# Level products on four quadrants in two banks, and the output gate's slots moved into the heads

## The chip, the cores and the metric

The kernel runs on the eight cores of one Trainium2 chip. Cores 0 to 3 each own a 128-row tile of a 512-row prompt, core 4 a 32-row sample, and cores 5 to 7 repeat core 4; no core waits for another. The metric is the device time of the slowest core, in microseconds (us).

## The reference

One layer of a hybrid encoder, everything in fp32. Cut to what matters here:

```python
mod = silu(c) @ ada_w + ada_b                      # -> shift, scale, gate
h = rms_norm(x, norm_w) * (1 + scale) + shift
z = h @ w_in                                       # q|k|v of A, gates, beta, decay, q, k, v of B, merge gates m_a, m_b
# branch A, per head: gated delta rule in blocks of 64 rows
m = where(strict, (k * beta) @ k.T * decay, 0)     # 64 x 64
t_inv = inverse(m + eye)
u = t_inv @ (v * beta); w = t_inv @ (k * beta * exp(G))
# over the blocks: v_new = u - w @ s;  o = (q * exp(G)) @ s + a @ v_new;  s = s * g_last + kg.T @ v_new
# branch B: band attention with an additive bias
merged = sigmoid(m_a) * (o_A @ w_proj_a) + sigmoid(m_b) * (o_B @ w_proj_b)
y = x + gate * (merged @ w_out)
```

## The kernel before

**Weight slots.** Each core streams all weights from HBM in 576 slots of 256 KB. `weight_slots` writes down their order. A slot is a product of one 128x512 piece of weights. The kinds are `unit` (q, k, v of one head of branch A over all 512 rows; a k or v slot is cut into four places on TensorE, a q slot is one), `own` (blocks 0 to 13 of 16 slots, for the core's own 128 rows: gates of A, eight merge gates 2 to 9, then q and gate of branch B), `kv` (64 slots of four places, k and v of branch B), `gate` (4 blocks of 16, the third column group of `ada_w`), `proj_a`, `proj_b` and `out`. Before the slots there is a stage that computes shift and scale from `ada_w` (L1801); behind the units of the eight heads come own 10 and 11, then the kv window, then the tail of `proj_b` and `out`.

**Splitting.** All slots but `gate` are computed in three fp32r products of a high and a low part (L1816 for own, kv, proj and out, L1835 to L1840 for units). ScalarE makes the high part (L513, `split_hi`), GpSimd or VectorE the low one (L520, `split_lo`); `low_turns` gives GpSimd 9 of 12 in the heads and 7 of 12 in the window. `gate` slots are used as they land, as plain fp32, by one matmul of 128x32 weights each (L1811), slot k on column group k % 4 of the array; a matmul of fp32 is two passes in the trace.

**Landing ring.** SyncE issues the loads in order into six buffers (`raw`, slot n into n % 6) until the window's end. Load n waits until slot n - 6 is out of its buffer: for a split slot that is its low part, for a gate slot it is the matmul itself (semaphore `used`). `split_ends` says, for each slot n, which later slots are split at TensorE's slot n: three ahead in the heads, two in the window. On ScalarE, VectorE and GpSimd these splits stand in the program ahead of the other work of that place.

**Places and steps.** A place is a quarter of a unit or kv slot, or one slot of the others: about 0.7 us of TensorE. A head has 56 places (`GRID`). The table `STEP` gives each step of branch A a place counted from its head's start, up to 124, so the steps of two heads overlap. Every engine walks the places in order and does its splits, then the steps of the place. The steps named later, with places in a head's 56: `nat0` and `grow` on TensorE at 37 (the transpose of k, and the sums of decay L1516, which read `gbc`, shown as tile `kn`), `gbc` on GpSimd at 36 (L1327), `k_evac` on ScalarE at 37, `q_turn` on TensorE at 74 (18 of the next 56), `intra` at 78 (22), `w` at 77 (21) and `u` at 81 (25), with their evacuations by ScalarE, `qT` at 77, `cin0` at 22, `w` at 79.

**Levels.** The inverse of `m + eye` is built for the four tiles t of 128 rows, two blocks c of 64 rows in each, by five levels: X = mask(Mn' Sm) (`level_x`, L1555, mask on VectorE L974), Tm = Sm' (`level_t`, L1539, into bank NAT, evacuated by ScalarE, L591; for level 0 made by GpSimd, L1338 and L1339), Sm = Sm - Tm' X (`level_y`, L1569, subtraction on VectorE L982). Each product is eight 64x64 matmuls, the blocks c = 0 and 1 on two diagonal quadrants of the array. Places: x0 53, y0 55, t0 and x1 57, y1 59, and so on to y4 71.

**PSUM.** Own blocks 0 to 11 take banks 2 and 3 in turn, 12 and 13 bank NAT (4). Gate block c takes NAT; behind each block VectorE copies the four partial rows (L1148), a matmul with ones sums and spreads them over 128 rows (L1727, `gate_spread`), and VectorE adds them to the bias (L1156).

## Time and profile before

| | before |
|---|---|
| time, median of 3 runs | 1113.78 us (1110.22 to 1200.2) |
| profiled execution, own time | 1105.75 us |
| its span, slowest core (4) | 1104.0 us (cores: 1088.1 to 1104.0) |
| TensorE busy | 986.5 us, 89% |
| VectorE, ScalarE, GpSimd busy | 500.3, 458.9, 557.0 us |
| loaded from HBM | 197.2 MB |

The profile divides the span into slices and stages, lists groups of instructions with their mean time and the idle time ahead of them, and gives a timeline of single instructions. "PE" is TensorE, "PEld" its weight loads, "DVE" VectorE, "ACT" ScalarE, "POOL" GpSimd, "SP" SyncE. A row of the timeline gives a start, a duration that includes the latency of the array, so neighbours overlap, and in brackets the idle time ahead and who ended it; what a matmul costs TensorE is the distance from its start to the next one's. The stage of shift and scale ends at about 150 us, the units and own 0 to 9 run to about 655 us, the window follows to about 970 us, and the tail ends at 1104 us.

### The profile page before, as it was taken

The numbers are of one execution on the slowest core, as the hardware profiler recorded it, in microseconds if no ns is written. First come the engines' busy times: TensorE is split into PE (matmuls) and PEld (weight loads), VectorE is DVE, ScalarE is ACT, GpSimd is POOL, SyncE is SP. The second block draws the span as 40 slices with busy tenths as digits, with TensorE's granted clock in tenths as the row PEclk, the third lists the DMA queues.
The fourth block names the chain that finished last, engine by engine and source line by source line (L and its number), as shares of the span: only waits on it lengthen the run. The fifth ranks groups of instructions, "written<-read, shape, count | busy, mean of one in ns | idle before, by whom it ended". The sixth has DMA issues, their size and how long they took to land.

```text
span 1104.0 us, 16746 instructions; the slowest of 8 cores (1088.1 to 1104.0 us)
## 1 busy us (share of the span) xinstructions
PE 986.5 (89%) x6264; PEld 705.6 (64%) x6264; DVE 500.3 (45%) x891; ACT 458.9 (42%) x999; POOL 557.0 (50%) x529
## 2 busy tenths in 40 slices
PE   1686758999999999999999998999998997998876
PEld 0222135778787878878787876886555654786644
DVE  1012264545546354454546366336411116538966
ACT  1231123636354455445454556353312113446663
POOL 2002254866667585857667588467412126633221
PEclk9998968999999999999999999999999999999999
DMA  9899923554546555545555467666765556578996
GB/s 252 253 322 285 329 74 96 158 142 125 158 125 159 143 135 134 154 124 134 149 134 156 126 186 217 169 189 198 183 213 156 173 169 190 145 212 246 265 304 198
DMA packets 137605, 200.97 MB, mean 182 GB/s; under 512 B 11293, under 2 KB 63766, under 8 KB 136884
## 3 DMA queue, kind: packets, MB, share of 16 engines
q1 hardware_dynamic: 129024, 184.59, 58.6%
q10 hardware_dynamic: 8052, 14.66, 4.4%
q0 software_dynamic: 448, 0.65, 0.5%
q8 instruction: 50, 0.82, 0.3%
q14 instruction: 31, 0.25, 0.1%
HBM read 197.20 MB, written 2.66 MB: 181 GB/s over the span
## 4 chain that ended last, share of the span: by engine, by line
PE 63%; DMA 16%; DVE 8%; POOL 6%; issue 4%; ACT 2%; SPq 1%; ACTq 0%; POOLq 0%; DVEq 0%
PE ps L1816 26%; PE ps L1840 15%; DMA wide_raw<-in_ada_w 9%; POOL wlo L520 3%; PE ps L1801 2%; DMA gA<-in_w_out 2%; DMA raw<-in_w_in 2%; PE ps L1492 2%; PE ps L1811 2%; PE ps L1539 2%; DVE wlo L520 2%; PE ps L1569 2%; PE ps L1835 2%; PE ps L1555 2%; PE ps L1629 1%
## 5 line engine op out<-in xcount | busy, mean ns | idle before, releaser
L520 POOL TENSOR_TENSOR wlo<-raw,whi 128x512 fp32r<-128x512 f32 x213 | 290.4, 1374 | 256.7 <-ACT whi L513 256.3
L1816 PE MATMUL ps<-whi,H 128*128 128x512 f32 x892 | 325.7, 413 | 22.2 <-POOL wlo L520 7.2
L513 ACT ACTIVATE whi<-raw 128x512 fp32r<-128x512 f32 x340 | 207.9, 631 | 215.7 <-DMA raw<-in_w_in 117.1
L1816 PEld LDWEIGHTS ps<-whi,H 128*128 128x128 f32 x892 | 168.7, 189 | 90.7 <-issue 25.7
L520 DVE TENSOR_TENSOR wlo<-raw,whi 128x512 fp32r<-128x512 f32 x127 | 112.0, 887 | 182.7 <-ACT whi L513 182.0
L1816 PE MATMUL ps<-wlo,H 128*128 128x512 f32 x446 | 176.0, 395 | 0.0
L1840 PE MATMUL ps<-H,whi 128*128 128x512 f32 x352 | 119.2, 420 | 0.0
L520 POOL TENSOR_TENSOR Ol<-raw,Oh 128x512 fp32r<-128x512 f32 x69 | 93.3, 1361 | 43.6 <-ACT Oh L513 43.5
L1801 PE MATMUL ps<-wide_raw,cz 128*32 128x512 f32 x256 | 70.7, 719 | 47.0 <-DMA wide_raw<-in_ada_w 45.4
L1816 PEld LDWEIGHTS ps<-wlo,H 128*128 128x128 f32 x446 | 84.8, 190 | 12.4 <-issue 0.7
L1460 POOL TENSOR_TENSOR H<-xT,H 128x512 fp32r<-128x512 f32 x16 | 23.3, 1471 | 122.3 <-ACT H L819 122.3
L1840 PE MATMUL ps<-H,wlo 128*128 128x512 f32 x176 | 70.4, 400 | 0.0
L1840 PEld LDWEIGHTS ps<-H,whi 128*128 128x128 f32 x352 | 62.6, 194 | 11.8
L513 ACT ACTIVATE Oh<-raw 128x512 fp32r<-128x512 f32 x96 | 58.6, 633 | 24.8 <-DMA raw<-in_w_in 15.1
L1801 PEld LDWEIGHTS ps<-wide_raw,cz 128*32 128x32 f32 x256 | 10.6, 117 | 88.5 <-DMA wide_raw<-in_ada_w 77.8
L1816 PE MATMUL ps<-Oh,H 128*128 128x512 f32 x132 | 54.0, 422 | 0.6 <-POOL Ol L520 0.6
L1840 PE MATMUL ps<-H,Oh 128*128 128x512 f32 x160 | 53.6, 416 | 0.0
L1008 DVE TENSOR_TENSOR Vn<-U,ps 64x128 f32<-64x128 f32 x64 | 18.2, 284 | 57.2 <-PE ps L1616 56.9
L1811 PE MATMUL ps<-raw,cz 128*32 128x512 f32 x128 | 36.9, 604 | 3.5 <-DVE kB L1156 3.5
L1016 DVE SCALAR_TENSOR_TENSOR St<-St,glb,ps 128x128 f32<-128x128 f32 x64 | 22.1, 345 | 38.2 <-PE ps L1629 37.9
L1840 PEld LDWEIGHTS ps<-H,wlo 128*128 128x128 f32 x176 | 34.0, 193 | 8.0
L591 ACT COPY Tm<-ps 128x256 f32<-128x256 f32 x32 | 11.9, 373 | 65.0 <-PE ps L1539 65.0
(301 smaller groups left out, 1630.7 us busy)
## 6 DMA issues: line engine op xcount, KB each, us to landing
raw<-in_w_in SPq DMA_DIRECT2D x384, 256.0 KB, 3.3
wide_raw<-in_ada_w SPq DMA_DIRECT2D x64, 512.0 KB, 9.4
raw<-in_ada_w SPq DMA_DIRECT2D x64, 256.0 KB, 3.7
raw<-in_w_out SPq DMA_DIRECT2D x40, 256.0 KB, 7.6
raw<-in_w_proj_a SPq DMA_DIRECT2D x24, 256.0 KB, 5.1
raw<-in_w_proj_b SPq DMA_DIRECT2D x20, 256.0 KB, 4.7
sig<-in_x ACTq DMA_DIRECT2D x4, 1024.0 KB, 12.0
gA<-in_w_out SPq DMA_DIRECT2D x12, 256.0 KB, 7.4
```

What stands on the lines that cost most here:

```text
L513: act.activation(by_block(part(n, 0)), by_block(landing(n)), ACT.Copy).then_inc(s["hi"], 1)
L520: eng.tensor_tensor(by_block(part(n, 1)), by_block(landing(n)), by_block(part(n, 0)).bitcast(F32), ALU.subtract).then_inc(s[sem], 1)
L1016: stt(S, S, glb[:, n % 2, h, t:t + 1], ps[:, STA, P:2 * P], ALU.mult, ALU.add).then_inc(s["ss_new"], 1)
L1460: pool.tensor_tensor(Hl[:, k, :], xT[:, k, :], Hh[:, k, :].bitcast(F32), ALU.subtract).then_inc(s["h_lo"], 1)
L1492: return pe.transpose(out, in_, eye[0:k, 0:k])
L1539: ins = mm(ps[r, b, t * CH:(t + 1) * CH], src[r, t, :], eye[r, r], start=True, stop=True)
L1555: ins = mm(ps[r, LEV, t * CH:(t + 1) * CH], Mn[r, t, :], Sm[r, t, :], start=True, stop=True)
L1569: ins = mm(ps[r, LEV, (T + t) * CH:(T + t + 1) * CH], Tm[r, t, :], X[r, t, :], start=True, stop=True)
L1801: ins = mm(ps[32 * j:32 * j + 32, 2 * (c % 2) + half, :], cz[:, k, :], wide_raw[:, m % ADA_RING, half * SLOT:(half + 1) * SLOT], start=k = ...
L1811: mm(ps[32 * j:32 * j + 32, NAT, :], cz[:, k, :], landing(n), start=k < 4, stop=k >= KT - 4).then_inc(s["used"], 1)
L1816: ins = mm(out, x, part(n, low), start=first and m == 0, stop=final and m == 2)
L1840: ins = mm(ps[:, ui % 2, :], part(n, low)[:, w], x[:, k, :], start=k == 0 and m == 0, stop=k == KT - 1 and m == 2)
```

## The change

The slots are put in another order. In each head 12 own slots and 8 gate slots stand where 20 own slots stood: the gates in two groups of four, at places 16 to 19 and 34 to 37 of a head's 56. Own blocks 6 to 9 (four merge gates) move behind own 13 into the window, where the gates stood. Gate slots now all add up in bank 3, one row of 32 for each block c (the column of `cz` is shifted by c); the rows are copied once, behind the last gate (`gate_rows`), and picked apart and spread in the tail (`gate_pick`, `gate_spread` at `SPREAD` + 6c + 2). Own 0 to 5 share bank 2, so each of them waits for the evacuation of the one before.

The lookahead of splits counts split slots only, and a slot whose buffer is held by a gate slot is split, in program order, behind that gate.

`level_x` and the transpose of Sm are issued together, 16 matmuls on all four quadrants into banks NAT and LEV; level 0 has its transpose too. VectorE masks X and then copies Tm, ahead of one signal; ScalarE's and GpSimd's work on Tm is gone. `level_y` and `w` use the four quadrants too, and `w` is evacuated by three copies for two. In `STEP` vn1 to vn3 and their neighbours move by a place or two.

```diff
+OWN_ORDER = (0, 1, 2, 3, 4, 5, 10, 11, 12, 13, 6, 7, 8, 9)
+
+
+def own_bank(b):
+
+    return 2 if b < 6 or b == 10 else 3 if b == 11 else 4
...
     slots = []
-    fill = [slot for b in range(10) for slot in block("own", b)]
+    own = [slot for b in OWN_ORDER[:6] for slot in block("own", b)]
+    gates = [slot for c in range(4) for slot in block("gate", c)]
     for h in range(HEADS):
-        slots += mixed([("unit", h, u, c) for u in range(3) for c in range(4)], fill, [2] * 8 + [1] * 4)
+        fill = []
+        for kind in "oooo" "gggg" "oo" "gggg" "oooooo":
+            fill.append((own if kind == "o" else gates).pop(0))
+        slots += mixed([("unit", h, u, c) for u in range(3) for c in range(4)], fill, [2, 2, 4, 0, 2, 4, 0, 2] + [1] * 4)
     slots += block("own", 10) + block("own", 11)
-    fill = block("own", 12) + block("own", 13)
-    for c in range(4):
-        fill += block("gate", c)
+    fill = [slot for b in OWN_ORDER[8:] for slot in block("own", b)]
     for j in range(4):
         fill += block("proj_a", j, HEADS)
     counts = [2] * 52 + [1] * 8 + [0] * 4
...
-        while end < len(SLOTS) and end <= n + LEAD[PLACES[n]] and PART_BEFORE[end] < n:
+        while end < len(SLOTS) and sum(SPLIT[n + 1:end + 1]) <= LEAD[PLACES[n]] and PART_BEFORE[end] < n and (LAND_BEFORE[end] < n or SPLIT[LAND_BEFORE[end]]):
...
-            def lt_evac(n):
-                def go(h):
-                    act.wait_ge(s["lt_ps"], 4 * h + n + 1)
-                    act.copy(Tm[:, :, :], tiles(NAT, CH)).then_inc(s["lt"], 1)
-                return go
-
             def w_evac(h):
                 act.wait_ge(s["w_ps"], h + 1)
-                act.copy(wq[:, 0:N - CH], ps[:, NAT, 0:N - CH])
-                act.copy(wq[:, N + CH:N + P], ps[:, NAT, N - CH:N]).then_inc(s["w_sb"], 1)
+                w = wq[:, 0:N].rearrange("p (t c n) -> p c t n", c=2, n=CH)
+                act.copy(w[:, 0, :, :], tiles(NAT, CH))
+                act.copy(w[:, 1, 0:T - 1, :], tiles(LEV, CH)[:, 0:T - 1, :])
+                act.copy(wq[:, N + CH:N + P], tiles(LEV, CH)[:, T - 1, :]).then_inc(s["w_sb"], 1)
...
                     dve.wait_ge(s["lx_ps"], 5 * h + n + 1)
-                    dve.tensor_tensor(X[:, :, :], tiles(LEV, CH), const(LEVEL2 + n // 2, n % 2 * CH, CH), ALU.mult).then_inc(s["lx"], 1)
+                    mask = con[:, LEVEL2 + n // 2, n % 2 * CH:(n % 2 + 1) * CH].unsqueeze(1).unsqueeze(1).to_broadcast([P, 2, 2, CH])
+                    dve.tensor_tensor(halves(X), level(0), mask, ALU.mult)
+                    dve.tensor_copy(halves(Tm), level(2 * P)).then_inc(s["lx"], 1)
...
-            def gate_row(c):
-                def go():
-                    dve.wait_ge(s["used"], LAST_SLOT["gate", c] + 1)
+            def gate_rows():
+                dve.wait_ge(s["used"], LAST_SLOT["gate", 3] + 1)
+                dve.tensor_copy(mrow[:, :], bank(3)).then_inc(s["gate_row"], 1)
+
+            def gate_pick(c):
+                def go():
                     if c:
                         dve.wait_ge(s["gate_ps"], c)
-                    dve.tensor_copy(mrow[:, :], ps[:, NAT, :]).then_inc(s["gate_row"], 1)
+                    dve.tensor_copy(pick[:, :], con[:, PAIR, CH + c:CH + c + 1].to_broadcast([P, P])).then_inc(s["gate_pick"], 1)
...
-            steps += [(end_of("gate", c), gate_row(c)) for c in range(4)] + [(end_of("gate", c) + 4, gate_add(c)) for c in range(4)]
+            steps.append((end_of("gate", 3), gate_rows))
+            steps += [(SPREAD + 6 * c, gate_pick(c)) for c in range(4)] + [(SPREAD + 6 * c + 4, gate_add(c)) for c in range(4)]
...
+            def four_quadrants(at, left, right, back=False):
+
+                for i in range(2):
+                    for t, c in ((i, 0), (2 + i, 0), (2 + i, 1), (i, 1)):
+                        k = c if t < 2 or not back else 1 - c
+                        o = c if t < 2 or back else 1 - c
+                        r = slice(k * CH, (k + 1) * CH)
+                        ins = mm(ps[o * CH:(o + 1) * CH, NAT + t // 2, at + i * CH:at + (i + 1) * CH], left[r, t, :], right(r, t), start=True, stop=True)
...
-                    for t in range(T):
-                        for c in range(2):
-                            r = slice(c * CH, (c + 1) * CH)
-                            ins = mm(ps[r, LEV, t * CH:(t + 1) * CH], Mn[r, t, :], Sm[r, t, :], start=True, stop=True)
-                    ins.then_inc(s["lx_ps"], 1)
+                    four_quadrants(0, Mn, lambda r, t: Sm[r, t, :])
+                    four_quadrants(2 * P, Sm, lambda r, t: eye[r, r]).then_inc(s["lx_ps"], 1)
                 return go
             def level_y(n):
                 def go(h):
                     pe.wait_ge(s["lx"], 5 * h + n + 1)
-                    if n == 0:
-                        pe.wait_ge(s["tm0"], h + 1)
-                    else:
-                        pe.wait_ge(s["lt"], 4 * h + n)
-                    for t in range(T):
-                        for c in range(2):
-                            r = slice(c * CH, (c + 1) * CH)
-                            ins = mm(ps[r, LEV, (T + t) * CH:(T + t + 1) * CH], Tm[r, t, :], X[r, t, :], start=True, stop=True)
-                    ins.then_inc(s["ly_ps"], 1)
-                return go
-
-            def level_t(n):
-                def go(h):
-                    pe.wait_ge(s["ly"], 5 * h + n + 1)
-                    turn_stack(Sm, NAT).then_inc(s["lt_ps"], 1)
+                    four_quadrants(P, Tm, lambda r, t: X[r, t, :], back=True).then_inc(s["ly_ps"], 1)
                 return go
             def w_rows(h):
                 pe.wait_ge(s["ly"], 5 * h + 5)
                 pe.wait_ge(s["kbg"], h + 1)
                 for t in range(T):
-                    ins = mm(ps[:, NAT, t * P:(t + 1) * P], kbg[:, t, :], Sb[:, t, :], start=True, stop=True)
+                    for c, f in ((0, 0), (1, 1), (0, 1), (1, 0)):
+                        r, o = slice(c * CH, (c + 1) * CH), slice(f * CH, (f + 1) * CH)
+                        ins = mm(ps[o, NAT + c, t * CH:(t + 1) * CH], kbg[r, t, o], Sb[r, t, r], start=True, stop=True)
...
             def gate_slot(n, c, k):
                 if k == 0 and c == 0:
-                    pe.wait_ge(s["own_free"], 14)
-                if k == 0 and c:
-                    pe.wait_ge(s["gate_sb"], c)
+                    pe.wait_ge(s["ada_row"], 8)
                 j = k % 4
-                mm(ps[32 * j:32 * j + 32, NAT, :], cz[:, k, :], landing(n), start=k < 4, stop=k >= KT - 4).then_inc(s["used"], 1)
+                mm(ps[32 * j:32 * j + 32, 3, :], cz[:, k, 3 - c:35 - c], landing(n), start=c == 0 and k < 4, stop=c == 3 and k >= KT - 4,
+                   skip_group_check=True).then_inc(s["used"], 1)
...
-                if k == 0 and 2 <= b < 12:
-                    pe.wait_ge(s["own_free"], b - 1)
-                if k == 0 and b == 12:
+                if k == 0 and b == 11:
+                    pe.wait_ge(s["gate_row"], 1)
+                elif k == 0 and b == 12:
                     pe.wait_ge(s["u_sb"], HEADS)
-                if k == 0 and b == 13:
-                    pe.wait_ge(s["own_free"], 13)
+                elif k == 0 and b:
+                    pe.wait_ge(s["own_free"], OWN_ORDER.index(b))
                 if b == 0:
                     pe.wait_ge(s["h_lo"], k + 1)
-                three(ps[:, 2 + b % 2 if b < 12 else NAT, :], Hh[:, k, OWN], Hl[:, k, OWN], n, k == 0, k == KT - 1).then_inc(s["used"], 1)
+                three(ps[:, own_bank(b), :], Hh[:, k, OWN], Hl[:, k, OWN], n, k == 0, k == KT - 1).then_inc(s["used"], 1)
```

Around the second group of gates and `grow` TensorE's rows of the change are these (raw,cz is a gate slot, Vn,kg the step sb1, con,aT is nat0, con,kn is grow; H,Oh and H,whi are units):

```order
L1616 MATMUL ps<-St,wq 128x128
L1841 MATMUL ps<-H,Oh 128x512 x2
L1841 MATMUL ps<-H,Ol 128x512
L1811 MATMUL ps<-raw,cz 32x512
L1629 MATMUL ps<-Vn,kg 128x128
L1811 MATMUL ps<-raw,cz 32x512 x3
L1500 MATMUL ps<-con,aT 128x128 x4
L1524 MATMUL ps<-con,kn 128x64 x4
```

Behind the group come nat0 and grow at once; the group itself is cut in 1 and 3 by the step sb1, as the first group of each head is cut in 3 and 1 by q_turn.

On GpSimd the stretch from q_norms (stq) to gbc (kn<-con,gg) of one head was this, with nine low parts:

```order
L1359 TENSOR_TENSOR stq<-stq,eG 128x1
L520 TENSOR_TENSOR wlo<-raw,whi 128x512 x3
L520 TENSOR_TENSOR Ol<-raw,Oh 128x512 x2
L520 TENSOR_TENSOR wlo<-raw,whi 128x512 x3
L520 TENSOR_TENSOR Ol<-raw,Oh 128x512
L1327 TENSOR_TENSOR kn<-con,gg 128x512
```

and is this in the change, with five:

```order
L1367 TENSOR_TENSOR stq<-stq,eG 128x1
L534 TENSOR_TENSOR wlo<-raw,whi 128x512
L534 TENSOR_TENSOR Ol<-raw,Oh 128x512 x2
L534 TENSOR_TENSOR wlo<-raw,whi 128x512 x2
L1340 TENSOR_TENSOR kn<-con,gg 128x512
```

The last `wlo` ahead of gbc belongs to the own slot at place 46, six slots behind the first gate of the second group. It lands in that gate's buffer.

TensorE's rows of one level were these (con,Sm is the transpose, Sm,Mn is x, X,Tm is y):

```order
L1539 MATMUL ps<-con,Sm 64x64 x8
L1555 MATMUL ps<-Sm,Mn 64x64 x8
L1840 MATMUL ps<-H,whi 128x512 x2
L1840 MATMUL ps<-H,wlo 128x512
L1840 MATMUL ps<-H,whi 128x512 x2
L1840 MATMUL ps<-H,wlo 128x512
L1569 MATMUL ps<-X,Tm 64x64 x8
```

and are these in the change:

```order
L1558 MATMUL ps<-Sm,Mn 64x64 x8
L1558 MATMUL ps<-con,Sm 64x64 x8
L1841 MATMUL ps<-H,whi 128x512 x2
L1841 MATMUL ps<-H,wlo 128x512
L1841 MATMUL ps<-H,whi 128x512 x2
L1841 MATMUL ps<-H,wlo 128x512
L1558 MATMUL ps<-X,Tm 64x64 x8
```

The number of matmuls of a level is the same (and eight more in level 0); they stand on other quadrants, and the distance from x to y is the same two places.

## Rows read from the trace of the kernel before

**Rows 1.** Windows: busy us of each engine, granted clock (PEclk), DMA share, GB/s
```profile
394.00:457.00 63.00, 62.85 (x547) 50.92 (x546) 31.65 (x69) 31.84 (x80) 42.90 (x43) 1.00 0.53 142
...
1000.00:1104.00 104.00, 81.79 (x356) 60.04 (x355) 78.33 (x113) 59.52 (x106) 22.43 (x16) 1.00 0.86 254
```

**Rows 2.** Timeline of TensorE in a head: start, us, line, out<-in, count
```profile
407.04 0.40 PE L1840 MATMUL ps<-H,wlo 128*128 128x512 f32 x1
407.36 0.68 PE L1539 MATMUL ps<-con,Sm 64*64 64x64 f32 x16
407.88 0.63 PE L1555 MATMUL ps<-Sm,Mn 64*64 64x64 f32 x16
408.44 0.73 PE L1840 MATMUL ps<-H,whi 128*128 128x512 f32 x2
...
410.26 0.68 PE L1569 MATMUL ps<-X,Tm 64*64 64x64 f32 x16
410.87 0.50 PE L1816 MATMUL ps<-whi,H 128*128 128x512 f32 x1
```

**Rows 3.** Timeline of TensorE in the window, around single and grouped gates
```profile
805.42 1.02 PE L1811 MATMUL ps<-raw,cz 128*32 128x512 f32 x2 [1.74 <-DVE kB L1156]
806.37 0.50 PE L1816 MATMUL ps<-whi,H 128*128 128x512 f32 x1
...
808.77 0.39 PE L1816 MATMUL ps<-wlo,H 128*128 128x512 f32 x1
809.00 0.39 PE L1816 MATMUL ps<-whi,H 128*128 128x512 f32 x1
809.32 1.06 PE L1811 MATMUL ps<-raw,cz 128*32 128x512 f32 x6
810.31 0.50 PE L1816 MATMUL ps<-whi,H 128*128 128x512 f32 x1
```

**Rows 4.** Timeline of all engines in a head, from a split to grow
```profile
442.93 0.63 ACT L513 ACTIVATE Oh<-raw 128x512 fp32r<-128x512 f32 x1 [2.60 <-PE ps L1840]
...
443.64 1.29 POOL L520 TENSOR_TENSOR Ol<-raw,Oh 128x512 fp32r<-128x512 f32 x1 [1.05 <-ACT Oh L513]
...
444.89 1.04 POOL L1327 TENSOR_TENSOR kn<-con,gg 128x512 f32<-128x512 f32 x1
...
445.87 0.60 PE L1492 MATMUL ps<-con,aT 128*128 128x128 f32 x4
...
446.30 1.00 PE L1516 MATMUL ps<-con,kn 128*128 128x64 f32 x8
```

**Rows 5.** Timeline: a gate pair and the load that waited for its buffer
```profile
825.57 1.05 PE L1811 MATMUL ps<-raw,cz 128*32 128x512 f32 x4
826.65 0.80 SPq L492 DMA_DIRECT2D raw<-in_ada_w  x2
```

**Rows 6.** Loads into raw issued from 420 to 450 us
```profile
DMA to landing us min/median/max: 2.6/3.0/3.7
```

**Rows 7.** Timeline of the window: a wait of TensorE, and the clock behind it
```profile
919.73 0.47 PE L1816 MATMUL ps<-whi,H 128*128 128x512 f32 x1 [4.17 <-DVE kB L1064]
```

**Rows 8.** Windows of the same place, TensorE alone: busy us, granted clock, DMA
```profile
916.00:920.00 4.00, 0.27 (x1) 1.00 0.95 295
920.00:924.00 4.00, 4.00 (x12) 0.57 0.52 174
924.00:928.00 4.00, 3.17 (x13) 1.00 0.41 124
```

**Rows 9.** Timeline of VectorE in level 2 of a head
```profile
415.97 0.41 DVE L974 TENSOR_TENSOR X<-ps,con 128x256 f32<-128x256 f32 x1
416.30 0.68 DVE L992 TENSOR_TENSOR vb<-ps,beta 128x512 f32<-128x512 f32 x1
```

**Rows 10.** Timeline of TensorE, the y product of that level
```profile
416.56 0.68 PE L1569 MATMUL ps<-X,Tm 64*64 64x64 f32 x16
```

**Rows 11.** Groups of instructions: the copy of Tm, busy us, mean ns, idle
```profile
L591 ACT COPY Tm<-ps 128x256 f32<-128x256 f32 x32 | 11.9, 373 | 65.0 <-PE ps L1539 65.0
```

**Rows 12.** Timeline of ScalarE in a head: the evacuation of q
```profile
429.77 0.27 ACT L614 COPY qnT<-ps 128x128 f32<-128x128 f32 x1 [2.43 <-PE ps L1492]
```

More of the change, by code:

```diff
@@ L78, in weight_slots @@
     counts = [2] * 52 + [1] * 8 + [0] * 4
-    for c in range(4):
-        end = 24 + 8 * c
-        counts[end] -= 1
-        counts[end + 1] += 1
     slots += mixed([slot for b in range(4) for slot in block("kv", b)], fill, counts) + fill
@@ L133 @@
         PART_BEFORE.append(-1)
-        PLACES.append(4)
+        PLACES.append(6)
         continue
-    count = 8 if at > WINDOW_END else 6 if what == "unit" or (what == "own" and b < 12) else 4
+    count = 8 if at > WINDOW_END else 6 if what == "unit" or (what == "own" and own_bank(b) < 4) else 4
     turn = sum(SPLIT[:at]) % count
@@ L236, in constants @@
     out[BLOCK] = same
-    out[PAIR] = -1.0 * ((r % CH // 2 == c % CH // 2) & (r % CH > c % CH))
+    out[PAIR] = np.where(c < CH, -1.0 * ((r % CH // 2 == c % CH // 2) & (r % CH > c % CH)), r % 32 == c - CH)
     out[ROWS_A] = (r < CH) & (c >= 0)
@@ L419, in const, with level, halves @@
             return con[:, n, lo:lo + width].unsqueeze(1).to_broadcast([P, T, width])
+        def level(at):
+            return ps[:, NAT:NAT + 2, at:at + P].rearrange("p b (t n) -> p b t n", n=CH)
+        def halves(buf):
+            return buf[:, :, :].rearrange("p (b t) n -> p b t n", b=2)
         def col(buf, n):
@@ L642, in _ @@
                           ("cin1", cin_evac(1)), ("exp1", conv_tanh(1)), ("cin2", cin_evac(2)), ("exp2", conv_tanh(2))]
-            for n in range(5):
-                if n < 4:
-                    head_steps.append((f"lt{n}", lt_evac(n)))
             head_steps += [("w", w_evac), ("u", u_evac), ("q_evac", q_evac), ("q_scaled", q_scaled), ("qT", qT_evac), ("load", state_load), ("o6", o_evac(6)), ("o7", o_evac(7)),
@@ L985, in go @@
                         r = slice(c * CH, (c + 1) * CH)
[L986 removed]
+                        ins = dve.tensor_tensor(Sb[r, :, r].rearrange("p (b t) n -> p b t n", b=2), halves(Sm)[r], level(P)[r], ALU.subtract)
                     ins.then_inc(s["ly"], 1)
@@ L1725, in go @@
                 def go():
-                    pe.wait_ge(s["gate_row"], c + 1)
-                    mm(bank(NAT), ones[:, :], mrow[:, :], start=True, stop=True).then_inc(s["gate_ps"], 1)
+                    pe.wait_ge(s["gate_pick"], c + 1)
+                    if c:
+                        pe.wait_ge(s["gate_sb"], c)
+                    else:
+                        pe.wait_ge(s["mrg_a"], 3)
+                    mm(bank(NAT), pick[:, :], mrow[:, :], start=True, stop=True).then_inc(s["gate_ps"], 1)
                 return go
-            steps += [(end_of("gate", c) + 3, gate_spread(c)) for c in range(4)]
+            steps += [(SPREAD + 6 * c + 2, gate_spread(c)) for c in range(4)]
             def merged_turn(j):
```

51 lines of the change are left out of this document (22 added, 29 removed), and 16 rows, old and new, of the table STEP.

## Prediction

> **What bounds the kernel now.** I read the windows of the profile first. In a stretch as long as one head TensorE is busy 62.85 of 63.00 us at full granted clock, while ScalarE and VectorE are at half and GpSimd at 43 us [rows 1]. So in the heads the order on TensorE is the time: whatever it no longer computes is gained, and whatever it waits is lost. In the last 104 us it is busy 82 us, with the DMA share at 0.86 [rows 1]: there the loads are the limit, and a microsecond more of TensorE mostly disappears. Then I read the timeline of TensorE for what one slot, one gate group and one level cost, from start to start, and last the way of one weight slot through the engines, because the change alters who frees a landing buffer.
>
> **Prices on TensorE.** A pass over 512 columns costs 0.23 us (808.77 to 809.00), so an own slot or a quarter of a unit 0.69. Three gate slots in a row cost 809.32 to 810.31, 0.99 us, and one alone 0.95 (805.42 to 806.37): gates on different column groups run together, the block costs what one costs. It starts 0.09 late (809.00 + 0.23), so 1.08 a block [rows 3]. A transpose and x take 1.08 us together, 0.52 of it for the first eight matmuls, and y takes 0.61 [rows 2].
>
> **Levels: gain.** On two quadrants eight matmuls cost 0.52. No row shows four quadrants at work. The bounds are 0.26 for eight (all four at once, as the gates' column groups are) and 0.52 (no more than two at once). I take 0.26, since a third gate added nothing to the block. Then transpose and x fall by 0.52 at four levels (level 0 has a transpose more, which eats its gain), y by 0.26 at five: 3.4 us per head. The smaller gain in w I leave at nothing, with one more copy on ScalarE.
>
> **Slots in the heads: small gain.** Eight own slots go, 8 x 0.69 = 5.5 us. The gates do not come as two blocks: the order shows q_turn and sb1 inside the groups, so they are four blocks, 4 x 1.08 = 4.3 (three in the first head). That is 1.2 us per head. Together 4.6 us per head, 38 us over eight.
>
> **grow: loss.** At the first gate slot of the second group (place 34), count from its start. Its buffer is free when it has been used: in the window SyncE issued the next load 1.08 us after a gate block's start (825.57 to 826.65) [rows 5]. The load that takes the buffer is the own slot of place 46; a load needs 2.6 us at least [rows 6], so it is there at 3.7. Its split stands on ScalarE ahead of k_evac and, as the order shows, on GpSimd ahead of gbc. From ScalarE's start of a split to the end of gbc the trace has 442.93 to 445.93, 3.0 us: 0.63, 1.29 and 1.04 with their handovers [rows 4]. gbc is there at 6.8. TensorE meanwhile does the single gate 0.95, sb1 about 0.2 (half of nat0's four matmuls, 0.43), the three gates 1.08 and nat0 0.5 [rows 3, 4], and stands at grow at 2.75. It waits 4.0 us, in each head. Before, gbc ended 0.4 us ahead of grow (445.93 against 446.30), and no load in front of it hung on something that TensorE had just done. Everything behind grow is held, units included, since TensorE keeps its order. With the median load of 3.0 it is 4.4.
>
> **Clock: loss.** There is a wait of that length in the window: 4.17 us [rows 7]. Full clock was granted up to 920 us, then 0.57 in the next 4 us, and full again [rows 8]: 1.7 us of work lost to the 1.2 GHz level. I add 1.7 for each head. Bounds: nothing, and 1.7.
>
> **Smaller losses.** (a) Level 2: X ended 0.18 us ahead of y (415.97 + 0.41, 416.56) [rows 9, 10]. The copy of Tm, 0.37 us on ScalarE [rows 11], now lies between on VectorE, and TensorE arrives 0.52 earlier: 0.8 us with the hand-over. The other levels had more room; I take none from them. (b) The first group has the same hook. Two splits hang on its gates and stand on ScalarE ahead of qT. The second load is issued at about 1.5, lands at 4.5 to 5.2 [rows 6], 0.63 for its split and twice 0.27 for qT [rows 4, 12]: intra can start at 5.7 to 6.4. TensorE reaches it at about 5.0 (0.99, q_turn 0.2, 1.04, three quarters 2.07, w 0.7). I take 1.1. (c) u waits for w's copies, which stand behind cin0, and cin0 for a unit that ends two places later than it did: 0 to 1, I take 0.5. (d) Own 0 to 5 in one bank: six evacuations of about 1 us once alternated between banks, and some are hidden by a unit; 0.4 per head. Together 2.8 us.
>
> **Sum of the heads.** Per head -4.6 + 4.0 + 1.7 + 2.8 = +3.9 us, times 8 less the block that head 0 saves: +30 us.
>
> **Window.** 64 own slots come, +44.2. By the order the gates stood there in 35 blocks: -37.8. The four spreads leave, each priced like a single gate with its gap: -4.2. They go to the tail, where the loads cover them; without that cover they cost the 4.2 again. The waits of gates for VectorE's addition go, 1.7 us for the one shown [rows 3], and I allow about 1 more. GpSimd gets some 37 of the 64 new splits, at 1.3 us 48 us more over 200, which it has room for. Net about -2 us. The 4.17 us wait stays: TensorE waited there for VectorE's evacuation of a kv block, which the change does not touch.
>
> **Total.** +28 us on the profiled execution's own 1105.75 gives 1133.8. The median shown is 1113.78, 0.7% above that execution, so I scale: 1142 us, 2.5% slower.
>
> **Rivals.**
> - *The quadrants add nothing.* For it: the rows show two at once at most, and 32 passes in 1.08 us could be the pace at which TensorE takes small matmuls. Against: three gates cost no more than one. Time: 27 us more, 1169. The Trainium skill says in "TensorE: Matmul & The Clock Gate", section "Wait — 56ns, not 53.3ns?", that start to start never falls below about 25 ns however small a matmul is. By an estimate from that figure the 32 passes of transpose and x would take 0.8 us for my 0.52, and the total would come to about 1157; the 0.52 us for 16 passes is 33 ns each and agrees with that rule or with mine.
> - *The wait at grow is partly hidden or the clock stays up.* Less clock loss and no small losses leave 8 x (4.0 - 4.6) = -5 and -3 for head 0 and window: 1106. For the middle between it and my sum, 1120 to 1130, speaks that the small losses are my weakest terms. It decides for "within 2%".
> - *Faster: the hook is not there.* If no split that hangs on a gate stands in front of gbc, 4.0 and 1.7 go; with half of the small losses the heads give -27, with the window -29, in all 1085. The durations leave it no room, since use and load alone take 3.7 us and TensorE is at grow after 2.75, so it decides only if the program's order on ScalarE or GpSimd is other than I read it.
> - *The window gets slower.* With own slots in one bank each block waits for its evacuation by ScalarE; six blocks at 1 us. A unit of 2.8 us lies between two blocks, so I give it little: 1148.
>
> **How the numbers follow.** My forecast (wait at grow with lost clock, quadrants at work) 0.55, of which about a quarter falls within 2%. Quadrants idle 0.13, all slower. Partly hidden 0.20, within 2%. Hook absent 0.09, faster. Window 0.03, slower. About 2% is what a measurement of this kernel can tell from no change: 1092 to 1136 is "same". Faster 0.09, same 0.34, slower 0.57. The range goes from the partly hidden case, 1106, to the idle quadrants, 1168.
>
> **What would show it.** In the profile after: TensorE's waits list L1524 (grow) with GpSimd's kn, eight times near 4 us, and half clock behind each; SyncE waits for the gates of the heads. If grow doesn't wait, my main term is wrong. The eight matmuls of y should take about 0.35 us from start to start, for 0.61. Gate blocks in the heads should cost 0.95 to 1.0 whether one or three. The head's period should be 66 to 67 us for 63, and the window should be as long as it was, within 4 us.

## The result, and the profile after

The changed kernel takes 1152.15 us (median of 4 executions) against 1112.0 us: ratio 1.0388, 95% interval 1.0332 to 1.0445, so 3.9% slower. Ratios leave out executions in which the cores of a die show a lower granted clock and a longer time (among them one of the four of the kernel before, 1200.2 us, and two of four with gbc early), so they differ a little from what the medians give. The forecast was 1142 us and 2.5% slower. The profiled execution took 1152.1 us, its slowest core 1150.3; that is 46 us more than the one before, where the forecast had 28. The sign, the wait at grow and the size of the heads' loss came as forecast; the sum of the heads did so in part because terms missed in opposite directions, and behind the heads the sign was wrong.

First the waits of TensorE on core 2 (line, releaser, us in total, times, longest):

```profile
PE ps L1524 <- POOL kn L1340: 32.2, 8, 4.5
PE ps L1817 <- POOL wlo L534: 21.9, 14, 3.1
...
PE ps L1600 <- ACT wq L625: 5.7, 6, 2.0
```

L1524 is grow: eight waits, one per head, 4.0 us each in the mean, and 32.3 us in all in the mean over the eight cores (30.0 to 34.2). The chain of the forecast stands in the timeline of all engines around one of them (start, busy us, engine, line, out<-in, count, idle before and its releaser):

```profile
465.06 1.05 PE L1811 MATMUL ps<-raw,cz 128*32 128x512 f32 x2
466.03 0.49 PE L1629 MATMUL ps<-Vn,kg 128*128 128x128 f32 x2
466.13 8.01 SPq L506 DMA_DIRECT2D raw<-in_w_in  x8
466.45 1.06 PE L1811 MATMUL ps<-raw,cz 128*32 128x512 f32 x6
467.44 0.66 PE L1500 MATMUL ps<-con,aT 128*128 128x128 f32 x4
469.59 0.63 ACT L527 ACTIVATE whi<-raw 128x512 fp32r<-128x512 f32 x1 [6.47 <-DMA raw<-in_w_in]
...
470.30 1.26 POOL L534 TENSOR_TENSOR wlo<-raw,whi 128x512 fp32r<-128x512 f32 x1 [5.82 <-ACT whi L527]
...
471.52 1.04 POOL L1340 TENSOR_TENSOR kn<-con,gg 128x512 f32<-128x512 f32 x1
472.61 1.97 PE L1524 MATMUL ps<-con,kn 128*128 128x64 f32 x8 [4.51 <-POOL kn L1340]
```

Read it from the first gate (465.06). SyncE issues the load 1.07 us later, at 466.13, as in [rows 5] (1.08). ScalarE's split starts when it has landed, 4.53 us after the gate where the forecast had 3.7; GpSimd's split and gbc follow, and grow starts at 7.55, forecast 6.8. TensorE stood there from 468.10. Then the clock of the same place (stretch, busy us of PE, PEld, DVE, ACT, POOL, granted clock, DMA share, GB/s):

```profile
470.00:471.00 1.00, 0.00 (x0) 0.00 (x0) 0.00 (x0) 1.00 (x8) 0.70 (x1) 0.91 1.01 231
471.00:472.00 1.00, 0.00 (x0) 0.00 (x0) 0.00 (x0) 1.00 (x4) 1.00 (x2) 0.50 0.97 308
...
476.00:477.00 1.00, 1.00 (x4) 0.85 (x4) 0.57 (x3) 0.00 (x0) 0.00 (x0) 0.50 0.00 0
477.00:478.00 1.00, 1.00 (x4) 0.79 (x3) 0.18 (x2) 0.79 (x4) 0.00 (x0) 0.68 0.00 0
```

The clock is already at 1.2 GHz before grow starts, and stays there until about 477.6. From 472.61 that is 5.0 us of work at half speed, so 2.5 us lost, where the forecast read 1.7 from [rows 8].

The levels, on TensorE of the same core:

```profile
430.14 0.46 PE L1558 MATMUL ps<-X,Tm 64*64 64x64 f32 x16
430.53 0.73 PE L1841 MATMUL ps<-H,whi 128*128 128x512 f32 x2
...
432.12 0.46 PE L1558 MATMUL ps<-Sm,Mn 64*64 64x64 f32 x16
432.40 0.41 PE L1558 MATMUL ps<-con,Sm 64*64 64x64 f32 x16
432.75 0.73 PE L1841 MATMUL ps<-H,whi 128*128 128x512 f32 x2
```

x takes 0.28 us from start to start, x with the transpose 0.63 (432.12 to 432.75) where [rows 2] had 1.08, and y 0.39 where they had 0.61. Whether four quadrants are the reason is tried below. The gates of the first group:

```profile
449.00 1.06 PE L1811 MATMUL ps<-raw,cz 128*32 128x512 f32 x6
449.99 0.33 PE L1500 MATMUL ps<-con,qn 128*128 128x128 f32 x1
450.16 0.27 PE L1500 MATMUL ps<-con,qg 128*128 128x128 f32 x1
450.36 1.05 PE L1811 MATMUL ps<-raw,cz 128*32 128x512 f32 x2
451.33 0.73 PE L1841 MATMUL ps<-H,whi 128*128 128x512 f32 x2
```

Three gates cost 0.99, one 0.97, and q_turn between them 0.37. A stretch as long as one head on this core, and the last 104 us, as in [rows 1]:

```profile
403.30:468.20 64.90, 60.51 (x554) 44.16 (x554) 28.41 (x66) 24.76 (x64) 32.70 (x34) 0.95 0.47 133
1046.00:1150.00 104.00, 87.20 (x381) 64.07 (x380) 82.15 (x122) 59.36 (x107) 23.57 (x17) 1.00 0.87 258
```

The first has 64.9 us, 4.4 of them idle. The 63.0 us of [rows 1] are no head: in the kernel before grow starts every 61.3 us on every core (59.8 once, in the first head). In the changed kernel the distances are 61.3 to 67.1 us, but for the third, which is 68.0 to 73.0 us on the eight cores. There TensorE waits a second time, and the clock falls a second time (core 4, timeline, and one stretch with the columns as above):

```profile
354.05 1.64 DVE L1058 TENSOR_TENSOR gA<-gA,rows 128x512 f32<-128x512 f32 x1
...
356.00 0.80 PE L1616 MATMUL ps<-St,wq 128*128 128x128 f32 x2 [2.33 <-DVE St L1024]
...
356.00:360.00 4.00, 4.00 (x43) 3.66 (x44) 2.31 (x4) 0.63 (x1) 2.50 (x2) 0.50 0.39 113
```

VectorE works on an own block (gA, L1054 and L1058, 352.23 to 355.69) ahead of the state that TensorE waits for. The forecast had no such term.

Over all eight cores the difference adds up. The heads run from the first start of a unit's matmul to the last; "lost to the clock" is half of TensorE's busy time in stretches at 1.2 GHz; "work" is what is left when that and the idle time are taken off. Every figure is worked out from all records of a profiled execution and is a mean over its cores; there is one such execution for each kernel, so the figures have no interval.

| kernel | heads | idle | lost to the clock | work | behind the heads |
|---|---|---|---|---|---|
| before | 502.0 | 16.9 | 6.7 | 478.4 | 450.1 |
| after | 534.2 | 52.0 | 29.7 | 452.5 | 462.1 |
| levels alone | 482.5 | 17.0 | 8.3 | 457.2 | 449.5 |
| levels on two quadrants | 508.3 | 16.1 | 7.9 | 484.3 | 450.0 |
| slots alone | 553.4 | 51.0 | 28.4 | 474.0 | 460.7 |
| gbc early | 507.3 | 39.6 | 14.3 | 453.4 | 460.6 |
| splits behind the gates | 502.5 | 36.9 | 11.6 | 454.0 | 461.3 |
| the same, norms and qT early | 485.2 | 25.4 | 6.4 | 453.4 | 462.0 |
| the same, kn late, LEAD 3, share 5 | 478.7 | 20.7 | 4.6 | 453.4 | 450.1 |

The changed kernel does 25.9 us less work in the heads and pays 35.1 of idle time and 23.0 of clock for it: +32.2. Behind the heads it loses 12.0, of which the records put 9.1 before the end of the window and 2.9 behind. The 9.1 of the window are 6.0 more idle time and 5.1 more lost to the clock, less 2.0 of work; in the tail work grows by 3.8 and little is covered. The other 3.3 lie ahead of the heads; every kernel tried here starts them at 145 to 148 us in the mean, the kernel before at 143.3. Why is open.

### The profile page after: what moved, and what is told of

It is laid out like the page before. It is cut to its first block, busy times and chain, and to the rows that moved or that the text cites. A ratio compares the mean times of both kernels' runs of the same rounds, so it can differ in the third digit from the quotient of the medians.

```text
span 1150.3 us, 17346 instructions; the slowest of 8 cores (1135.5 to 1150.3 us)
## 1 busy us (share of the span) xinstructions
PE 990.0 (86%) x6584; PEld 699.7 (61%) x6584; DVE 512.6 (45%) x941; ACT 455.1 (40%) x975; POOL 537.4 (47%) x503
## 4 chain that ended last, share of the span: by engine, by line
PE 59%; DMA 17%; DVE 9%; POOL 7%; issue 4%; ACT 3%; SPq 0%; ACTq 0%; POOLq 0%; DVEq 0%
PE ps L1817 24%; PE ps L1841 15%; DMA wide_raw<-in_ada_w 9%; DMA raw<-in_w_in 5%; PE ps L1558 3%; POOL wlo L534 3%; PE ps L1803 2%; PE ps L1500 2%; DMA raw<-in_w_out 2%; DVE H L534 2%; PE ps L1836 2%; DVE wlo L534 2%; PE ps L1616 1%; PE ps L1629 1%; PE ps L1811 1%
## 5 line engine op out<-in xcount | busy, mean ns | idle before, releaser
L527 ACT ACTIVATE whi<-raw 128x512 fp32r<-128x512 f32 x362 | 224.1, 632 | 305.7 <-DMA raw<-in_w_in 158.2
L534 DVE TENSOR_TENSOR wlo<-raw,whi 128x512 fp32r<-128x512 f32 x146 | 132.3, 912 | 181.6 <-ACT whi L527 181.6
L1841 PE MATMUL ps<-H,whi 128*128 128x512 f32 x448 | 164.8, 451 | 0.0
L534 POOL TENSOR_TENSOR Ol<-raw,Oh 128x512 fp32r<-128x512 f32 x55 | 75.5, 1379 | 66.3 <-ACT Oh L527 66.1
L1841 PEld LDWEIGHTS ps<-H,whi 128*128 128x128 f32 x448 | 84.3, 210 | 21.6 <-issue 6.7
L1841 PE MATMUL ps<-H,wlo 128*128 128x512 f32 x224 | 94.7, 423 | 0.0
L1841 PEld LDWEIGHTS ps<-H,wlo 128*128 128x128 f32 x224 | 46.3, 207 | 11.4
L1524 PE MATMUL ps<-con,kn 128*128 128x64 f32 x64 | 15.8, 428 | 32.2 <-POOL kn L1340 32.2
L1524 PEld LDWEIGHTS ps<-con,kn 128*128 128x128 f32 x64 | 14.3, 328 | 34.1 <-POOL kn L1340 34.1
L982 DVE TENSOR_TENSOR X<-ps,con 128x256 f32<-128x256 f32 x40 | 16.9, 422 | 35.9 <-PE ps L1558 35.8
```

What stands on the lines that cost most here:

```text
L527: act.activation(by_block(part(n, 0)), by_block(landing(n)), ACT.Copy).then_inc(s["hi"], 1)
L534: eng.tensor_tensor(by_block(part(n, 1)), by_block(landing(n)), by_block(part(n, 0)).bitcast(F32), ALU.subtract).then_inc(s[sem], 1)
L1524: ins = mm(ps[:, LEV, t * CH:(t + 1) * CH], gbc[:, t, :], con[:, STACK_A, 0:CH], start=True, stop=True)
L1841: ins = mm(ps[:, ui % 2, :], part(n, low)[:, w], x[:, k, :], start=k == 0 and m == 0, stop=k == KT - 1 and m == 2)
```

## Experiments: the two parts apart

**The levels alone.** The kernel before with the new level products and w, their masks and copies, and nothing of the slots (`four_quadrants`, `level_mask` and `w_rows` as in the diff above; `own_bank` and `OWN_ORDER` absent).

> The kernel before with the level products of the change alone (four quadrants in two banks, Tm copied by VectorE, w in four quadrants); gates stay in the window, own slots where they were. My theory: 3.4 us per head gained on TensorE (transpose and x 1.08 to 0.56 at four levels, y 0.61 to 0.35 at five), 27 us in all; the trace after shows no wait at level 2, so little is given back: ratio to the kernel before 0.975 to 0.981, about 1087. Rival A (the chain through VectorE is the limit at the levels, since two VectorE operations now stand between x and y): TensorE waits at L1577 or L1590 for 1 us or more per head and the gain is half: 1100. Rival B (the quadrants gain nothing over the heads): 1112.

Measured: 1083.42 us, ratio 0.9788 (0.9729 to 0.9847). Work falls by 21.2, idle time stays (16.9 to 17.0). No rival holds: the copy on VectorE costs next to nothing (in the heads TensorE waits 2.2 us for Tm, mean over the cores, where it waited 1.9 for Tm and Sm). The place where I had expected a loss, level 2, looks like this in one head (core 4, all engines):

```profile
406.18 0.46 PE L1546 MATMUL ps<-Sm,Mn 64*64 64x64 f32 x16
...
407.38 0.41 DVE L975 TENSOR_TENSOR X<-ps,con 128x256 f32<-128x256 f32 x1
...
407.71 0.41 DVE L976 COPY Tm<-ps 128x256 f32<-128x256 f32 x1
...
408.40 0.46 PE L1546 MATMUL ps<-X,Tm 64*64 64x64 f32 x16
```

X starts 1.20 us after the pair of x and transpose, where the head of [rows 9] had 2.08 (the pair at 413.89, x itself at 414.41): there VectorE worked without a pause from a split of 1.75 us (411.63) to X. Tm is ready at 408.12, 0.28 us ahead of y. Why 21.2 and not 27? Over all cores x with the transpose saves 0.45 (1.08 to 0.63) and not 0.52, and y 0.22 (0.61 to 0.39) and not 0.26: 8 x (4 x 0.45 + 5 x 0.22) = 23.2. Level 0 neither gains nor loses (0.61 to 0.63, with the transpose added), and w, which the forecast left at nothing, saves 0.18 a head (0.81 to 0.63). From grow to grow on core 4 that is 61.1 us of work before and 58.1 now, 3.0 a head for 3.4 forecast. The column of the heads has less than 8 x 3.0 since levels 2 to 4 of the last head stand behind its units.

**The slots alone.**

```diff
-    four_quadrants(0, Mn, lambda r, t: Sm[r, t, :])
-    four_quadrants(2 * P, Sm, lambda r, t: eye[r, r]).then_inc(s["lx_ps"], 1)
+    (level_x, level_y and level_t of the kernel before, Tm copied by ScalarE)
```

> The changed kernel with the old level products (two quadrants in one bank, transposes of their own, Tm copied by ScalarE); own and gate slots as changed. My theory (the two parts add up): the wait at grow stays 4.0 us in each head, and the 27 us of the levels come back: ratio near 1.06, about 1179. Rival (the changed levels also cost something that hides their gain, such as waits at intra or the level chain): 1152 to 1165. If grow waits less than 2 us here, the hook on the gate is not the whole cause.

Measured: 1171.78 us, ratio 1.057 (1.0533 to 1.0607). The product of the two parts, 0.9788 x 1.057 = 1.035, meets the 1.0388 of both within the intervals, so they add up, and all of the loss belongs to the slots (waits of TensorE, core 5):

```profile
PE ps L1528 <- POOL kn L1339: 32.3, 8, 5.2
PE ps L1831 <- POOL wlo L527: 21.1, 14, 3.1
```

**The same level products on two quadrants.**

```diff
-                        k = c if t < 2 or not back else 1 - c
-                        o = c if t < 2 or back else 1 - c
+                        k = o = c
```

> The kernel with the level products alone (ratio 0.979 to the kernel before), but each product of the levels stays on its own half (k = o = c), so the same 64 x 64 matmuls, in the same two banks and with the same waits and copies, use two quadrants of the array instead of four. w keeps its four. My theory (the gain is that four quadrants work at once): eight matmuls take 0.52 to 0.61 us again instead of 0.35, x with the transpose 1.08 instead of 0.62, and the time is back at 1105 to 1110 (ratio 0.995 to 1.0). Rival A (the gain came from the two banks or from the copy on VectorE instead of ScalarE): the time stays at 1083 to 1088. Rival B (w alone, or fewer steps): half of it, 1095.

Measured: 1115.01 us, ratio 1.006 (1.0035 to 1.0084). TensorE's timeline shows the old price with everything else as in the levels alone:

```profile
404.21 0.73 PE L1545 MATMUL ps<-Sm,Mn 64*64 64x64 f32 x16
404.72 0.68 PE L1545 MATMUL ps<-con,Sm 64*64 64x64 f32 x16
```

0.51 us from start to start, for 0.28. Between the two kernels work differs by 484.3 - 457.2 = 27.1 us, so the gain is the quadrants themselves; neither the banks nor the copy on VectorE gives anything. Without them the new form costs 5.9 us of work, mostly the transpose added at level 0 (about 0.5 in each head, 4 us in all).

## Experiments: the wait at grow

**gbc early.**

```diff
-        "gbc": 36, "k_norms": 40, "q_norms": 70, "o_norms": 119, "masks": 43,
+        "gbc": 33, "k_norms": 40, "q_norms": 70, "o_norms": 119, "masks": 43,
```

> The changed kernel with one number moved: gbc on GpSimd at place 33 instead of 36, so ahead of the split of the own slot of place 46, whose landing buffer is freed by the gate of place 34. My theory (TensorE waits at grow because gbc stands behind a split that hangs on a gate just used): the 4.0 us wait at L1524 goes in all eight heads, and with it the stretch of half clock behind it. The trace after shows that stretch 6.8 us long at 0.50, so about 2.8 us of work lost per head: 8 x (4.0 + 2.8) = 54 us off 1152, about 1098, ratio to the kernel before near 0.987. k_evac still stands behind ScalarE's split of the same slot, so up to 1 us per head may come back as a wait at knT (L1534): then 1106. Rival A (the low clock of the changed kernel has nothing to do with the wait): only the wait goes, 8 x 4.0 = 32 us: 1120. Rival B (the late load itself holds TensorE, wherever gbc stands): TensorE waits for the split of place 46 instead, and the time stays at 1145 to 1152.

Measured: 1122.05 and 1123.14 us, which is 1.012 of the 1109.44 beside them; two executions give no interval. One number in a table takes back about 30 us. grow waits once, 1.4 us on core 7. But the time is not the 1098 I expected (core 7):

```profile
PE ps L1629 <- DVE Vn L1016: 17.9, 11, 2.3
...
PE ps L1524 <- POOL kn L1340: 1.4, 1, 1.4
```

The timeline of one such wait, on core 7, shows who holds it:

```profile
515.71 1.29 POOL L534 TENSOR_TENSOR wlo<-raw,whi 128x512 fp32r<-128x512 f32 x1 [0.74 <-ACT whi L527]
...
517.36 1.57 POOL L1351 TENSOR_TENSOR stk<-stk,mhalf 128x4 f32<-128x4 f32 x1
...
519.67 0.69 DVE L959 TENSOR_TENSOR kn<-ps,stk 128x512 f32<-128x512 f32 x1 [1.62 <-POOL stk L1361]
...
520.39 0.29 DVE L1016 TENSOR_TENSOR Vn<-U,ps 64x128 f32<-64x128 f32 x1
...
520.74 0.49 PE L1629 MATMUL ps<-Vn,kg 128*128 128x128 f32 x2 [2.02 <-DVE Vn L1016]
```

The splits that hang on the gates also stand ahead of the norms on GpSimd; kn on VectorE waits for the norms, and Vn, whose product TensorE had ended by 517.31, stands behind kn. The wait is half as long and shows at another line. The clock at that place stays up (two stretches of core 7):

```profile
520.00:524.00 4.00, 3.26 (x19) 2.80 (x19) 1.57 (x6) 1.60 (x4) 1.20 (x3) 1.00 0.21 57
524.00:528.00 4.00, 4.00 (x41) 3.38 (x40) 3.60 (x7) 3.39 (x7) 3.77 (x3) 1.00 0.24 70
```

Over all cores idle time fell by 12.4 us and the clock's loss by 15.4: more came back through the clock than through the wait. Rival A is out, and so is B: TensorE's waits for low parts in the heads come to 0.1 us, mean over the cores.

**The splits behind the gates.**

```diff
-... and (LAND_BEFORE[end] < n or SPLIT[LAND_BEFORE[end]]):
+... and (LAND_BEFORE[end] < n and SPLIT[n] or SPLIT[LAND_BEFORE[end]]):
```

> The changed kernel with one more condition in split_ends: a split whose landing buffer a gate frees is issued only at a slot that is no gate, so the splits of places 46 and 47 stand at place 38, behind gbc (36) and k_evac (37), instead of 46 ahead of both. In the run with gbc early (1122 us) the wait at grow went, but TensorE waited 2.0 us per head at L1629 for Vn, because VectorE stood at kn, kn at GpSimd's norms, and these behind the two splits. My theory: the wait at grow goes here too; k_evac is earlier now, but GpSimd has both splits (2 x 1.3 us) ahead of k_norms, so the wait for Vn stays at 1.5 to 3 us per head: 1120 to 1130. Rival: norms were late because of k_evac alone; then both waits go and the time is about 1100.

Measured: 1124.95 us, ratio 1.0147 (1.0099 to 1.0194), as the theory had it; the wait for Vn is 18.3 us in 12 pieces on core 3, 16.5 in the mean over the cores (17.9 with gbc early). With k_evac ahead of the splits the norms are as late, so it is GpSimd's order that makes them so.

**Norms and qT ahead of them too.**

```diff
-        "gbc": 36, "k_norms": 40, ...
+        "gbc": 36, "k_norms": 37, ...
-        "q_scaled": 72, "qT": 77, ...
+        "q_scaled": 72, "qT": 75, ...
```

> As the run before, with k_norms on GpSimd at 37 instead of 40 (ahead of both splits) and qT on ScalarE at 75 instead of 77 (ahead of the splits of the first group). My theory: no chain in the head stands behind a split that hangs on a gate just used; waits at grow, for Vn and at intra all go, and no half clock is left in the heads. The heads then give the 3.4 us per head of the levels and the 1.2 of the slots: 8 x -4.6 = -37 against the kernel before, less 6 to 12 us that the window is slower: 1080 to 1088, ratio 0.972 to 0.98. Rival A (the splits of 46 and 47 come too late now, since GpSimd starts them after the norms): TensorE waits at places 46 to 48 for wlo, 1 to 3 us per head: 1095 to 1105. Rival B (other losses of the slots part that I have not seen): over 1110.

Measured: 1104.27 us, ratio 0.997 (0.9941 to 0.9999). From 1.0388 that is some 46 us: so much of the changed kernel's time was the hook, with the clock that it cost. The waits at intra are gone (3.3 us in the changed kernel, mean over the cores). Still I missed by 20. The heads are 16.8 us shorter than before, not 37: the slots gain 3.8 us of work over the levels alone, not 9.6, and TensorE still waits 9.1 us for Vn, which VectorE holds though the norms are there by 444 (core 4):

```profile
443.79 0.20 POOL L1361 TENSOR_TENSOR stk<-stk,egl 128x4 f32<-128x4 f32 x1
...
445.87 1.17 DVE L534 TENSOR_TENSOR Ol<-raw,Oh 128x512 fp32r<-128x512 f32 x1 [1.34 <-ACT Oh L527]
...
446.95 0.68 DVE L959 TENSOR_TENSOR kn<-ps,stk 128x512 f32<-128x512 f32 x1
447.66 0.29 DVE L1016 TENSOR_TENSOR Vn<-U,ps 64x128 f32<-64x128 f32 x1
...
448.01 0.49 PE L1629 MATMUL ps<-Vn,kg 128*128 128x128 f32 x2 [0.86 <-DVE Vn L1016]
```

And the 12 us behind the heads stay whole (462.0).

## Experiments: behind the heads

In the window after (core 4) TensorE waits 16.2 us in 11 pieces for GpSimd's wlo, before 4.6 in 5. The longest, on core 2, in the timeline of all engines:

```profile
823.68 0.63 ACT L527 ACTIVATE whi<-raw 128x512 fp32r<-128x512 f32 x1 [3.58 <-PE ps L1817]
...
824.40 1.67 POOL L1402 TENSOR_TENSOR kB<-kB,shared 128x512 f32<-128x512 f32 x1 [0.49 <-DVE kB L1093]
825.03 0.63 ACT L527 ACTIVATE whi<-raw 128x512 fp32r<-128x512 f32 x1 [0.71 <-PE ps L1817]
...
826.24 0.85 POOL L1426 TENSOR_TENSOR shared<-kmask,Bp 128x256 f32<-128x256 f32 x1
827.05 0.72 POOL L1427 TENSOR_TENSOR shared<-kmask,Bp 128x256 f32<-128x256 f32 x1
827.73 2.49 POOL L534 TENSOR_TENSOR wlo<-raw,whi 128x512 fp32r<-128x512 f32 x2
829.05 0.67 PE L1817 MATMUL ps<-whi,H 128*128 128x512 f32 x1 [3.10 <-POOL wlo L534]
```

GpSimd does the cache addition and the spread of the bias, 3.4 us, ahead of a split whose high part is long there. In the mean over the cores these waits grow from 5.8 to 16.7 us. My reading: in the kernel before many slots of that part were gates, which need no split, and such a block of GpSimd was covered; own slots in their place are not. GpSimd was idle a third of the window all the same (204 busy us in 310 on core 2).

**A smaller share for GpSimd.**

```diff
-POOL_SHARE = [9, 7, 2]
+POOL_SHARE = [9, 5, 2]
```

> The changed kernel with GpSimd's share of the splits in the window at 5 of 12 instead of 7 of 12; heads and tail unchanged. In the window after, TensorE waits about 16 us in all at L1817 for GpSimd's wlo, against 5 before. Theory 1 (GpSimd has too many splits there, with 64 new ones in the window, and the steps of the attention between them): those waits fall to under 8 us and the time falls by 8 to 12 us to about 1142; the waits for grow stay. Theory 2 (the splits are late because only two slots are split ahead, whichever engine does it): the waits move to VectorE's wlo, and the time stays within 3 us of 1152. Theory 3: VectorE gets too full (it also evacuates), and it is slower by 5 or more.

Measured: 1148.65 us, ratio 1.0368 (1.0326 to 1.0411), which is no difference that this can tell from 1.0388. Behind the heads 457.4 for 462.1; the waits moved in part: in the window of its core 5 they are 9.6 us for GpSimd's wlo and 8.5 for VectorE's. Between theories 1 and 2.

**A longer lead, on the mended heads.**

```diff
-LEAD = {8: 5, 6: 3, 4: 2}
+LEAD = {8: 5, 6: 3, 4: 3}
```

> As hook_full, with LEAD of the slots that share four places at 3 instead of 2 (that is the window: own slots of bank 4 and kv slots). Theory 1 (the waits for wlo in the window come because a split is issued only two slots ahead, behind steps of the attention that wait): they fall from about 19 us to under 10, and the time is 5 to 10 us below hook_full. Theory 2 (GpSimd and VectorE are held by long steps of the attention, whatever the lead): waits and time stay within 3 us. Theory 3: with four places a lead of 3 makes ScalarE wait for the slot just used, with its evacuations behind it: slower by 5 or more.

Measured: 1099.94 us, ratio 0.9916 (0.9884 to 0.9949) against 0.997: 4 to 6 us less, 3.1 of them behind the heads (458.9). The waits for GpSimd's wlo fall to 5.5 us, but others take their place, and idle time in the window hardly changes (23.3 to 22.8).

**The lead on the levels alone.** The same line in that kernel.

> The kernel with the level products alone (ratio 0.979 to the kernel before) with LEAD 3 instead of 2 for slots that share four places. Its window waits 8.5 us for GpSimd's wlo; the same step took 0.5% off the kernel with the hooks mended. Theory 1 (the lead is what those waits lack): 3 to 5 us faster, about 1079, ratio 0.974 to 0.976. Theory 2 (with gates between the own slots a split has time enough, and the waits have other causes): within 2 us of 1083.

Measured: 1091.95 us, ratio 0.9838 (0.9766 to 0.9911). No gain; behind the heads 453.0 for 449.5. Theory 1 is out there: with gates between the own slots a longer lead brings nothing.

**kn behind Vn.** Mended heads, LEAD 3, and:

```diff
-        ... "decay": 39, "k_scales": 42,
+        ... "decay": 39, "k_scales": 44,
```

> The kernel with the hooks mended and LEAD 3 (ratio 0.992), with k_scales on VectorE at 44 instead of 42, so behind vn3 (99, which is 43 of the next head): TensorE still waited 0.86 us per head at L1629 for Vn, which stood behind kn. Theory (that wait is only the order on VectorE): it goes, 6 to 7 us off, ratio 0.985 to 0.987, about 1093. Rival (kn becomes late for knT at place 45): TensorE waits at L1500 for kn 0.5 to 1 us per head and the time stays near 1100. Either way it should stay above the kernel with the levels alone (0.979), since the window after has 12 us more of waits and the gates in the heads give back at most 1.2 us per head.

Measured: 1095.03 us, ratio 0.9866 (0.9794 to 0.9938). The heads are 481.3 for 483.4. The point is where the theory put it, but the interval holds both; the trace decides in part. The wait for Vn falls from 8.9 to 5.1 us (mean over the cores), so it is not only this order, and TensorE waits 0.2 us once on one core for kn at L1500, so the rival is out.

**And the smaller share with it.**

> As the run before, with GpSimd's share of the splits in the window at 5 of 12 instead of 7. Alone on the changed kernel this step took 4 us off the time behind the heads (462.1 to 457.4 in the mean over the cores). Theory (GpSimd too full and lead too short are two causes of one wait, and add up in part): 2 to 4 us below the run before. Rival (with lead 3 the share no longer matters, or VectorE becomes the late one): within 2 us, or slower.

Measured: 1085.62 us, ratio 0.979 (0.9728 to 0.9853). Behind the heads 450.1 for 459.4, the value of the kernel before. Lead and share together do what neither did alone: in the window idle time falls to 17.0 us (17.7 in the kernel before, 23.7 in the changed one), and TensorE's waits for GpSimd's low parts to 2.7 (17.1 in the changed kernel), means over the cores. So the 12 us behind the heads were the lateness of splits, by lead and share together, and the clock behind the waits; how they divide between the two is not shown. That version is some 66 us faster than the changed kernel and as fast as the levels alone (0.9788), which need none of it. The table gives it 3.8 us less in the heads and takes that back ahead of them and behind, so the gates in the heads bring nothing that the time shows, and the simplest kernel that beats both is the one with the level products only.

## Why the prediction was right, and where not

- **Levels, -27.2 us over the heads: 6 too much.** Measured -21.2 of work in the heads; by the work of one head it is 3.0 for 3.4, and part of the last head's gain falls behind the heads. Quadrants at work (rival out) and their worth of 27.1 against two quadrants are right; x with its transpose was counted 0.07 too cheap (0.63 for 0.56) and y 0.04 (0.39 for 0.35). The rule of "TensorE: Matmul & The Clock Gate" in the Trainium skill (section "Wait — 56ns, not 53.3ns?", no start to start below about 25 ns) gives by estimate 0.8 us for transpose and x; the 0.63 us for 32 passes are 20 ns each, so the trace does not agree with it for products on different quadrants.
- **Slots in the heads, -10.7: more than half of it was not there.** Measured -4.7 (452.5 against 457.2). A gate block of 0.97 to 0.99 is as forecast, but sb1 and q_turn, at 0.42 and 0.37 between two blocks, were priced at 0.2 (between other products sb1 takes 0.24, at 436.21 on core 2). That gives 3 us over eight heads. u takes 0.90 for 0.81 and intra 0.23 for 0.14 (means over the cores), 1.5 us more; the rest was not traced.
- **grow, +32: right**, 32.2 on core 2, each step in its place. The load took 0.8 longer than taken, and TensorE arrived 0.3 later.
- **Clock, +13.6: mis-sized.** It was +23.0. The term took one stretch of the window [rows 8] as the price of every such wait, and called it the upper bound; behind grow the lower level lasts longer, 2.5 us of work lost in the head shown, and the third head pays a second time.
- **Smaller losses, +22.4: the term that failed most.** All idle time beside grow is +2.9. Level 2 and u show no wait worth a row; intra waited 3.3 us in the mean over the cores (5.7 on core 2) and not 8.8. The 0.18 us of slack at level 2 [rows 9, 10] came from a head in which VectorE was late by a long split, and I took it for every head. The wait of 2.2 us for the state, behind an own block's evacuation, was not among the terms.
- **Sum of the heads, +30 for +32.2.** Too much gain (12 us) and too little clock (9) are made up by losses that didn't come (20). The sum is better than its terms. The head's period was forecast at 66 to 67 us for 63; the 63 was a stretch that I took for a head, and the periods are 61 to 67 us, with one of 68 to 73, for 61.3.
- **Window, -2: wrong sign**, +9.1. Work fell by 2.0, but idle time rose by 6.0, where the term had waits falling, and the loss to the clock by 5.1, which it did not have. The step "GpSimd gets some 37 splits more, which it has room for" counted busy time and not what stands ahead of each split. The rival of the slower window named another cause (evacuations of the bank): ScalarE's eN and sig held TensorE 3.4 us there on core 4 (eN 1.5 in the kernel before).
- **Tail, 0: +2.9.** The spreads, four of about 1 us, were hardly covered by the loads: 3.8 us more of work, against 0.2 less idle time and 0.9 less lost to the clock.

## What to carry to other kernels

A buffer that the last reader has just freed puts load, split and everything queued behind that split on TensorE's path: look for what stands behind a late step on each in-order engine, and move the short steps that the path needs (here gbc, the norms, qT) ahead of it; when the wait moves to another line, follow it there. Price a wait of some microseconds with the clock that it costs, which was in these heads more than half of the wait again (23.0 for 35.1). And before taking the room of an engine from its busy share, see which long steps of it stand ahead of the new ones, since slots without a split may also be what gives the splits time.
